# Gates and branch products with tokens on partitions, and residual parts made by GpSimd, in a two-block float32 transformer kernel

### Which function is being tuned?

```python
h = rms_norm(x, g_mix_pre)
proj = h @ w_in
aq, ak, av, hq, hf, hi, hg, gate_a, gate_b = split(proj)
y_attn = sliding_window_attention(rotary(aq), rotary(ak), av, sinks)
y_hgrn = rms_norm(hgrn2_recurrence(hq, hf, hi), gnorm) * silu(hg)
merged = (sigmoid(gate_a) * (y_attn @ w_attn_branch)        # 2048 -> 2048 gates,
          + sigmoid(gate_b) * (y_hgrn @ w_hgrn_branch))     # 1024 -> 2048 branches
x = x + rms_norm(merged @ w_out, g_mix_post)                # residual "ffn"
h = rms_norm(x, g_ffn_pre)
x = x + rms_norm((silu(gate(h)) * up(h)) @ w_down, g_ffn_post)            # residual "ple"
e = (p @ w_ple_proj) * sigmoid(rms_norm(x, g_ple_pre) @ w_ple_gate)
x = x + rms_norm(e, g_ple_post)                                           # residual "mix2"
# second block: attention mixer of two kinds, then a convolved feed-forward, then a norm
```

### Which lines change?

Three things change. The groups `ga`, `wa`, `gb` and `wb` become quarters with the tokens on partitions: ScalarE takes the sigmoid straight out of the bank with the norm's root as its scale, VectorE multiplies by the branch product straight out of its bank, and the merged result is turned back by 32 transposes on TensorE and split into `XS`. `gb` now comes as four quarters ahead of all of `wb`. Next, at a joint the entries of chunks (`cross`, `enter`) run ahead of the batch's split (`URGENT`), and for the joint `mix2` VectorE's first steps stand in another order. Last, of the eight residual parts of each joint VectorE makes the first three and GpSimd the other five, in two instructions for each half of the tokens (scale, then add) in place of VectorE's fused one. The agenda also moves a few steps by some ticks.

```diff
+OWN_PARTS = 3
...
-    mix1 += [[whole("ga", n, "w_in", ("ga", n))] for n in range(NC)]
+    mix1 += [values("ga", q, "w_in") for q in range(4)]
     for f in range(2):
-        mix1 += [[whole("wa", n, "w_attn_branch", n, 0, 8)] for n in range(8 * f, 8 * f + 8)]
+        mix1 += [quarter("wa", q, "w_attn_branch", q, 0, 8) for q in (2 * f, 2 * f + 1)]
         mix1 += [[whole("hg", h, "w_in", ("hg", h))] for h in range(4 * f, 4 * f + 4)]
-    for n in range(NC + 1):
-        if n < NC:
-            mix1 += [[whole("gb", n, "w_in", ("gb", n))]]
-        if n:
-            mix1 += [[whole("wb", n - 1, "w_hgrn_branch", n - 1, 0, 8)]]
+    mix1 += [values("gb", q, "w_in") for q in range(4)]
+    mix1 += [quarter("wb", q, "w_hgrn_branch", q, 0, 8) for q in range(4)]
     mix1 += [quarter("wout", q, "w_out", q) for q in range(4)]
...
+         "ga": [(0, 1), (2, 7), (0, 1), (2, 7)], "wa": [(0, 1), (2, 7), (1, 7), (0, 2)],
+         "gb": [(2, 7), (0, 1), (2, 7), (0, 1)], "wb": [(2, 7), (0, 1), (2, 7), (0, 1)],
...
+        def part_made(name, c):
+
+            s = step_of(c)
+            return added if s < OWN_PARTS else filled, (name, s)
...
+            def merge(g):
+
+                yield 3
+                for k in range(2):
+                    b = 5 + k
+                    clear(b)
+                    for m in range(2):
+                        on.wait_ge(t_dve, (g.g, m))
+                        for x in range(2):
+                            c = 4 * g.q + 2 * k + x
+                            t = eng.transpose(bank[b][:, T * x + P * m:T * x + P * m + P], XT[:, m, c * P:(c + 1) * P], ident)
+                    t.then_inc(crossed.next(("merged", g.q, k)), 1)
+                    free[b] = [(ready, ("merged", 4 * g.q + 2 * k))]
...
+        URGENT |= {t for n in CROSS for t in CROSS[n]}
...
+            def quarter_of_gates(g):
+
+                o = XT if g.kind == "ga" else gated
+                if g.kind == "gb":
+                    on.wait_ge(combined, (by["hg", 3].g, "on"))
+                on.wait_ge(n_dve, ("mix", "root"))
+                for m in range(2):
+                    if m:
+                        yield 1
+                    on.wait_ge(gemm, ("half", g.g, m))
+                    eng.activation(o[:, m, cut(g.q)], bank[g.banks[m]], ACT.Sigmoid, scale=roots_of("mix")[:, m:m + 1]).then_inc(
+                        t_act.next((g.g, m)), 1)
...
+            def quarter_of_branch(g):
+
+                o = XT if g.kind == "wa" else gated
+                gate = by["ga" if g.kind == "wa" else "gb", g.q]
+                for m in range(2):
+                    if m:
+                        yield 1
+                    part = o[:, m, cut(g.q)]
+                    on.wait_ge(gemm, ("half", g.g, m))
+                    on.wait_ge(t_act, (gate.g, m))
+                    tt(part, part, bank[g.banks[m]], ALU.mult).then_inc(t_dve.next((g.g, m) if g.kind == "wa" else (g.g, "gated", m)), 1)
+                    if g.kind == "wb":
+                        on.wait_ge(t_dve, (g.g, "gated", m))
+                        x = XT[:, m, cut(g.q)]
+                        tt(x, x, part, ALU.add).then_inc(t_dve.next((g.g, m)), 1)
...
+                if name == "mix2":
+                    for m in range(2):
+                        product(m)
+                    sum_of_half(n, 0, (g.g, "square", 0))
+                    gain(0)
+                    sum_of_half(n, 1, (g.g, "square", 1))
+                    root_of_half(n, 0)
+                    gain(1)
+                    root_of_half(n, 1)
+                    for s in range(2):
+                        for m in range(2):
+                            make(s, m)
...
-                    for s in range(3, len(STEPS)):
-                        if parts_at[s] == tick:
-                            for m in range(2):
-                                make(s, m)
...
+            def make_rest(name):
+
+                n, _, _ = ENDS[name]
+                for s in range(OWN_PARTS, len(STEPS)):
+                    a, b = STEPS[s]
+                    q = (b - 1) // QUARTER
+                    last = by[{"ffn": ("wout", q), "ple": ("down1", (q, 2)), "mix2": ("ple", q) if q < 3 else ("proj", 3)}[name]]
+                    for m in range(2):
+                        on.wait_ge(n_dve, (n, "root", m))
+                        on.wait_ge(t_dve, (last.g, m) if name == "ffn" else (last.g, "gain", m))
+                        eng.tensor_scalar(Y[:, m, a:b], Y[:, m, a:b], roots_of(n)[:, m:m + 1], None, ALU.mult).then_inc(
+                            filled.next((name, s, "scaled", m)), 1)
+                    for m in range(2):
+                        on.wait_ge(filled, (name, s, "scaled", m))
+                        t = eng.tensor_tensor(XT[:, m, a:b], XT[:, m, a:b], Y[:, m, a:b], ALU.add)
+                    t.then_inc(filled.next((name, s)), 1)
```

More of the change, by code:

```diff
@@ L198, in units_of @@
     return (n + UT - 1) // UT
-TILES_OF = {"hf": 1, "hq": 2, "wa": 1, "hg": 2, "gb": 1, "wb": 1, "gate1": 2, "value1": 1,
+TILES_OF = {"hf": 1, "hq": 2, "hg": 2, "gate1": 2, "value1": 1,
             "misc": 2, "aq": 1, "uv": 1, "gate2": 3, "value2": 2}
@@ L224, in __init__ @@
                 for k, g in enumerate(s):
+                    if g.kind == "hg" and g.i in (0, 4):
+                        ring = 0 if g.i == 0 else 1
                     if g.kind in ("hi", "bv"):
@@ L227, in __init__ @@
                         ring += 1
+                    elif g.kind == "o0":
+                        own = self.by["bv", 1].banks[0]
+                        g.banks = (own, 7) if g.q % 2 == 0 else ((own + 1) % 3, (own + 2) % 3)
                     elif g.kind in BANKS:
@@ L423, in program @@
         Y = region(0, 2 * D).rearrange("p (m n) -> p m n", m=2)
+        gated = region(0, 2 * D).rearrange("p (m n) -> p m n", m=2)
         pbuf = region(4096, 2 * T).rearrange("p (c t) -> p c t", c=2)
@@ L479, in program @@
         squared, spread = signal("squared"), signal("spread")
-        rooted, root, added = signal("rooted"), signal("root"), signal("added")
+        rooted, root = signal("rooted"), signal("root")
+        added, filled = signal("added"), signal("filled")
         placed = signal("placed")
@@ L521, in step_of @@
             return [a <= P * c < b for a, b in STEPS].index(True)
+        def part_made(name, c):
+            s = step_of(c)
+            return added if s < OWN_PARTS else filled, (name, s)
         BEFORE = {n: e - g.last - 1 for n, (_, g, e) in ENDS.items()}
-        def made_at(name, s):
-            _, g, e = ENDS[name]
-            return g.last + s - 3 if s - 3 <= BEFORE[name] else e + STEPS[s][0] // P - 4
         def entered_at(name, c):
@@ L541, in piece_of @@
             return [a <= c < b for a, b in PIECES].index(True)
-        ROOT_OF = {"hf": "mix", "hq": "mix", "hi": "mix", "ga": "mix", "hg": "mix",
-                   "gb": "mix", "gate1": "ffn", "value1": "ffn", "misc": "mix2", "iq": "mix2", "kv": "mix2",
+        ROOT_OF = {"hf": "mix", "hq": "mix", "hi": "mix", "hg": "mix",
+                   "gate1": "ffn", "value1": "ffn", "misc": "mix2", "iq": "mix2", "kv": "mix2",
                    "aq": "mix2", "bq": "mix2", "bk": "mix2", "bv": "mix2", "gate2": "ffn2", "value2": "ffn2"}
@@ L619, in cross @@
                     else:
-                        on.wait_ge(added, (name, step_of(c)))
+                        on.wait_ge(*part_made(name, c))
                     for m in range(2):
@@ L635, in turn @@
             def turn(g):
-                yield TURN[g.i] + 3 - (g.last + 1)
+                yield TURN[g.i] + (5 if g.i == 2 else 3) - (g.last + 1)
                 for k, _ in enumerate(a_turned[g.i]):
                     if k and g.i == 2:
-                        yield TURN[g.i] + 5 - (g.last + 1)
+                        yield TURN[g.i] + 7 - (g.last + 1)
                     b = 7 if g.i == 2 else 5 + k
@@ L862, in tensor @@
                     agenda.at(g.last + 1, turn(g))
+                elif g.kind == "wb":
+                    agenda.at(g.last, merge(g))
                 elif g.kind == "misc":
@@ L869, in tensor @@
             for name in ("mix", "ffn", "mix2", "ffn2"):
-                agenda.at(NORM_AT[name] + 2, spread_root(name))
+                agenda.at(NORM_AT[name] + (5 if name == "mix" else 2), spread_root(name))
             agenda.at(TABLE, table())
@@ L928, in consumed @@
                 by_act, by_dve = (t_act, (g.g, m)), (t_dve, (g.g, m))
-                if g.kind in ("ple", "hi", "bv") or g.kind == "down1" and g.i[1] == 0 or g.kind == "proj" and g.q < 3:
+                if g.kind in ("ple", "hi", "bv", "ga", "gb") or g.kind == "down1" and g.i[1] == 0 or g.kind == "proj" and g.q < 3:
                     return [by_act]
@@ L1052, in quarter_of_heads @@
                 for k, o in enumerate(a_turned[g.i]):
-                    yield at + 4 + (2 * k if g.i == 2 else k) - g.last
```

(75 more changed lines are left out.)

### What did one profiled run look like?

How to read it: one execution, slowest core, us unless ns; L and a number is a source line. 1 busy time by engine, 2 the same in 40 slices (tenths; PEclk the granted TensorE clock), 3 DMA queues, 4 the chain that set the end, 5 groups by cost and what they waited for, 6 DMA issues and landing times.

```text
span 2697.9 us, 39773 instructions
## 1 busy us (share of the span) xinstructions
PE 2662.9 (99%) x14234; PEld 2269.1 (84%) x14234; DVE 1924.4 (71%) x3685; ACT 1548.3 (57%) x3044; POOL 17.5 (1%) x36
## 2 busy tenths in 40 slices
PE   9999999999999999999999999999999999999998
PEld 7888897888888888888887788987888888888887
DVE  6877778775777467657756678666688858866885
ACT  7674545565655555545556565555566646655664
POOL 0000000000000000000000000000000000000000
PEclk9999999999999999999999999999999999999999
DMA  8454545657566666666655555545656666656665
GB/s 276 147 165 149 169 142 177 217 187 226 181 188 188 205 207 188 184 198 188 188 184 168 162 159 173 165 141 162 182 178 190 186 196 187 189 187 194 188 193 157
DMA packets 136820, 493.08 MB, mean 183 GB/s; under 512 B 15704, under 2 KB 16216, under 8 KB 135856
## 3 DMA queue, kind: packets, MB, share of 16 engines
q1 hardware_dynamic: 134064, 479.98, 57.7%
q0 software_dynamic: 2272, 10.31, 1.2%
q10 hardware_dynamic: 288, 0.26, 0.0%
HBM read 488.37 MB, written 4.21 MB: 183 GB/s over the span
## 4 chain that ended last, share of the span: by engine, by line
PE 93%; DVE 3%; ACT 1%; DMA 1%; issue 1%; SPq 0%; DVEq 0%; ACTq 0%
PE bank L583 92%; DMA raw<-in_ws_mix 1%; DVE lo L1542 1%; DVE X L1545 0%; ACT hi L1020 0%; PE bank L622 0%; ACT sq_t L1112 0%; DVE arena L1545 0%; DVE arena L1542 0%; DVE arena L2177 0%; DVE XS L1545 0%; DVE u_t L1542 0%; PE bank L682 0%; ACT arena L1455 0%; PE bank L814 0%
## 5 line engine op out<-in xcount | busy, mean ns | idle before, releaser
L1542 DVE TENSOR_TENSOR lo<-raw,hi 128x512 fp32r<-128x512 f32 x1804 | 1233.6, 690 | 720.1 <-ACT hi L1020 652.4
L1020 ACT CAST hi<-raw 128x512 fp32r<-128x512 f32 x1804 | 1108.9, 620 | 917.8 <-PE bank L583 897.2
L583 PE MATMUL bank<-XS,hi 128*128 128x512 f32 x4272 | 1179.0, 397 | 4.3 <-DVE XS L1545 2.7
L583 PEld LDWEIGHTS bank<-XS,hi 128*128 128x128 f32 x4272 | 731.3, 189 | 110.7 <-issue 5.8
L583 PEld LDWEIGHTS bank<-XS,lo 128*128 128x128 f32 x4272 | 655.6, 189 | 91.2 <-DVE lo L1542 0.4
L583 PE MATMUL bank<-XS,lo 128*128 128x256 f32 x4272 | 680.5, 281 | 0.0
L583 PE MATMUL bank<-hi,HS 128*128 128x512 f32 x1696 | 472.2, 390 | 1.3 <-DVE u_t L1542 1.3
L583 PEld LDWEIGHTS bank<-hi,HS 128*128 128x128 f32 x1696 | 316.7, 188 | 66.9 <-issue 2.4
L583 PE MATMUL bank<-lo,HS 128*128 128x512 f32 x848 | 278.3, 389 | 0.2 <-DVE lo L1542 0.2
L583 PE MATMUL bank<-hi,XS 128*128 128x512 f32 x960 | 271.6, 397 | 4.2 <-DVE XS L1545 3.6
L583 PEld LDWEIGHTS bank<-hi,XS 128*128 128x128 f32 x960 | 178.0, 190 | 44.4 <-issue 5.2
(11 more groups left out here) (191 smaller groups left out, 1135.8 us busy)
## 6 DMA issues: line engine op xcount, KB each, us to landing
raw<-in_ws_ffn SPq DMA_DIRECT2D x528, 512.0 KB, 3.8
raw<-in_ws_mix SPq DMA_DIRECT2D x338, 512.0 KB, 3.6
raw<-in_ws_ple SPq DMA_DIRECT2D x35, 512.0 KB, 3.9
arena<-in_gains POOLq DMA_DIRECT2D x4, 1024.0 KB, 6.8
arena<-in_xt SPq DMA_DIRECT2D x8, 256.0 KB, 5.7
X<-in_xt POOLq DMA_DIRECT2D x1, 2048.0 KB, 10.4
t5rows<-t5row POOLq DMA_DIRECT2D x8, 256.0 KB, 5.3
out<-arena SPq DMA_DIRECT2D x8, 256.0 KB, 2.8
```

Source lines behind the costliest of these rows:

```text
L583: return eng.matmul(o, l, r, start=start, stop=stop, skip_group_check=True)
L1020: eng.copy(hi[:, b % SPL, :], raw[:, u % RAW, part * BW:(part + 1) * BW]).then_inc(halved.next(b), 1)
L1542: return eng.tensor_tensor(o, a, b, op)
```

### What were the times without the change?

| | before |
|---|---|
| median of 3 runs | 2698.54 us (2697.69 to 2699.17) |
| profiled execution: time / span | 2699.74 us / 2697.9 us |
| TensorE busy | 2662.9 us, 99% |
| VectorE busy | 1924.4 us, 71% |
| ScalarE busy | 1548.3 us, 57% |
| GpSimd busy | 17.5 us, 1% (36 instructions, all that are listed are DMA issues) |
| chain of waits that ended last, by engine | TensorE 93%, VectorE 3%, ScalarE 1%, DMA 1%, issue 1% |

### What was predicted before the run?

TensorE, busy throughout at clock 1.00, was taken as the bound where the change acts. Terms of -8.7 - 4.5 + 4.5 - 2.5 gave about -11 us: 2687 us predicted, range 2679 to 2698.

### Did it help?

The edit hardly moved the run time (-0.19%).

The changed kernel takes 2694.24 us (median, 2691.16 to 2696.94) beside 2698.87 us of the kernel before in the same measurement: the ratio is 0.9981, with a 95% interval of 0.9974 to 0.9988. The medians differ by 4.6 us, where about 11 us were forecast; the time lies inside the range.

A forecast was written before the change was run, and what follows sets the result against it.

The forecast's parts named there:

- TensorE's work per batch: In the four branch matrices, 192 batches going from 1.395 us (weights stationary) to 1.350 us (tokens stationary) remove 8.7 us.
- The transposes: 32 added TensorE transposes of 272 ns: 8.7 us without overlap, estimated at about 4.5 us because records overlap.
- The waits: TensorE's waits: 4.5 us for VectorE to empty a bank at the gated branches removed, 2.5 us gained at joints.
- The joints: At three block joints TensorE waits 11.7 us for X and XS, mostly for the first part; 2.5 us counted gained.
- The way to the other side: At three joints GpSimd's 4.8 us a part against TensorE's 2.8 costs about 30 us, near 2717 us; slower 0.14.
- twice VectorE's time a pass: At the joints, GpSimd's likelier speed: some 3 us a part, hidden by the lead it has.

### Why was the prediction right in direction and wrong in size?

The main cause of the measured outcome: the tokens on partitions shortened TensorE's own work as forecast, but the change's new schedule made TensorE wait longer in three places (at the merge, which turns the merged result back to features on partitions, at the second block's output, and at the first heads), and that took back most of the gain: three stretches of the stream lost 14.0 us (3.8 of them the transposes, which were forecast) of the 19.4 that the others won. With the merge two ticks later, the first norm's steps at their old ticks and two banks swapped, all three of which only change when or where the same work is done, the kernel took 2681.70 us, ratio 0.9933 (0.9919 to 0.9946) against the kernel before, where the change as it was made has 2694.24 us and 0.9981 (0.9974 to 0.9988).

Two misses partly cancelled: the waits that nobody counted cost more than the whole gain that is left, and the joints of the blocks gave 8.0 us more than was counted. With the 2.5 us counted there the profiled execution would have been about 2.5 us longer than that of the kernel before and not 5.5 us shorter (an estimate from these numbers). So the right direction, and the time inside the range, are in part luck.

**TensorE's work per batch: right.** The forecast took 1.395 us for a batch with weights stationary and 1.350 with tokens stationary, 8.7 us over 192 batches. The gate quarters of the changed kernel run at 1.351 us a batch (242 records in 54.5 us, six a batch).

**The transposes: right in size.** 4.5 us were estimated for the 32 new ones. The 174 ns a record named beside it would make 5.6 us, so the 4.5 was not worked out from it. Measured, 0.87 us for six, with 0.27 for one, makes 0.12 us each and 3.8 us in all. The Trainium skill ("TensorE: Matmul & The Clock Gate", Part 4: PE-mode transpose) gives about 275 ns for one of 128x128 in bf16 in a kernel; the 272 ns here, in float32, agree, though in a row each adds less than half of that.

**The waits: the step that failed.** The sum had 7.0 us of waits removed, 4.5 at the gated branches and 2.5 at the joints, and put the waits that the new order adds at nothing, without a reason. TensorE's waits went from 25.4 to 23.7 us, 1.7 less. The step listed what the change takes away and did not walk the new order for what it makes wait:

- Each of the four merges begins its transposes before VectorE has added the second half of the tokens: four waits of 0.99 us. With the merge two ticks later they are gone, and the stretch from the last branch product to the residual is 4.9 us shorter.
- In the second block's output the last quarter of the first half of the features empties bank 0 last, and the next quarter begins in it: a wait of 2.57 us. The change had given these quarters other banks; a wait of 1.3 us that the kernel before had earlier in the output is gone with that. With the two banks swapped that stretch is 3.4 us shorter, the lower clock behind the wait included.
- The root of the first norm now spreads in the tick in which the first heads are transposed, and the last heads are transposed two ticks later: the waits there grow from 3.0 to 4.2 us. With the old ticks and the clock at 1.00 the stretch takes as long as before; with the new ones 1.25 us more, and up to 4.4 in the profiles in which the clock fell as well. That the ticks make it fall is not shown, as it fell once with the old ones too.
- At the gated branches 1.8 us of the 4.5 stayed, now for the weights' lower half (`lo`) and not for the bank.

**The joints: won by more than forecast, and not by GpSimd.** 2.5 us were counted, on the ground that most of the waiting there is for the first part; that was misread, as the longest wait for `XS`, 3.2 us, ended 12 us behind the first transposes of its joint. The three joints are 10.5 us shorter. TensorE's waits there fell from 11.4 to 6.6 us. Part of the rest goes with the clock. Around the second and third joint (us, PE busy (records), clock, DMA share, GB/s), in the kernel before, behind waits of 3.2 and 3.9 us:

```profile
1425.00:1450.00 25.00, 21.30 (x88) 0.86 0.44 132
1525.00:1550.00 25.00, 20.74 (x90) 0.86 0.34 109
```

and in the changed one:

```profile
1425.00:1450.00 25.00, 23.27 (x111) 1.00 0.46 147
1525.00:1550.00 25.00, 22.69 (x118) 0.93 0.38 121
```

At the second joint 0.14 of 25 us is about 3.5 of its 5.4 us (an estimate); with the output's two banks swapped the clock was 0.93 there in the profile, and that joint won 4.0 us and not 5.4. At the third joint the clock decides less: with the merge later, and with the entries of chunks behind the split, it was 1.00 there, and the joint was no shorter (3.3 us won, with a wait of 1.6 us for GpSimd, and 4.3, beside 4.3 with 0.93).

With all residual parts back on VectorE the joints are still 10.1 us shorter and the kernel takes 2693.4 us, so in the sum GpSimd brought nothing that can be measured: it won 1.7 us at the second joint and lost 1.1 at the first. With the entries of chunks behind the split again the joints are still 8.2 us shorter. What is left for the third joint, by elimination, is the new order of the first steps there, on VectorE and on ScalarE; it was not undone alone, and the other two were undone one at a time. The traces fit it: VectorE's two products there start 2.8 us apart in the kernel before and 0.95 us apart in the changed one, and the first transposes wait 1.3 us where they waited 3.9.

**The way to the other side: its price was right, its consequence not.** The rival to the forecast was that TensorE would wait for GpSimd's parts at every joint. It took 1.2 us for each of GpSimd's instructions, 4.8 us for a part beside 2.8 us in which TensorE crosses two chunks, and 30 us over three joints. The rows of GpSimd in the changed kernel (busy us, mean ns):

```profile
L2393 POOL TENSOR_SCALAR arena<-arena,cols 128x256 f32<-128x256 f32 x24 | 29.3, 1231 | 511.6 <-DVE cols L1732 511.5
L2397 POOL TENSOR_TENSOR X<-X,arena 128x256 f32<-128x256 f32 x24 | 21.5, 913 | 0.0
...
L2393 POOL TENSOR_SCALAR arena<-arena,cols 128x384 f32<-128x384 f32 x6 | 7.4, 1244 | 0.0
L2397 POOL TENSOR_TENSOR X<-X,arena 128x384 f32<-128x384 f32 x6 | 6.4, 1090 | 0.0
```

A part of 256 columns takes 2 x 1.23 + 2 x 0.91 = 4.3 us. But TensorE waited for GpSimd only once in the profiled execution, for 1.3 us (twice, 3.0 us together, with the merge later). The timelines of GpSimd and TensorE at the first joint show why (the first and the last part, and TensorE's transposes of the chunks):

```profile
685.64 2.17 POOL L2393 TENSOR_SCALAR arena<-arena,cols 128x256 f32<-128x256 f32 x2
687.78 1.88 POOL L2397 TENSOR_TENSOR X<-X,arena 128x256 f32<-128x256 f32 x2
...
704.64 2.42 POOL L2397 TENSOR_TENSOR X<-X,arena 128x384 f32<-128x384 f32 x2
```

```profile
689.04 0.38 PE L631 MATMUL bank<-cst,X 128*128 128x128 f32 x2
690.67 0.38 PE L631 MATMUL bank<-cst,X 128*128 128x128 f32 x2
...
703.97 0.38 PE L631 MATMUL bank<-cst,X 128*128 128x128 f32 x2
707.11 0.44 PE L631 MATMUL bank<-cst,X 128*128 128x128 f32 x2 [1.34 <-POOL X L2397]
```

TensorE crosses a chunk in 1.63 us, not 1.4, as the transposes stand between the batches; two chunks take 3.3 us, so GpSimd falls back by 1.0 us a part and not by 2. The forecast's own 3 us a part was too low, and the lead hid the 4.3 all the same, but for that one wait. It also starts with a lead, since VectorE's three parts feed the first five chunks. Five parts take 21.4 us, and only the last comes late.

GpSimd's work also slows VectorE's, which takes back part of the relief. The splits of a batch between 685 and 707 us, at the first joint, in the changed kernel and in the one before (count, busy us, mean ns):

```profile
L1576 DVE TENSOR_TENSOR lo<-raw,hi 128x512 fp32r<-128x512 f32 x15 | 12.9, 877 | 2.6 <-ACT hi L1046 2.5
```

```profile
L1542 DVE TENSOR_TENSOR lo<-raw,hi 128x512 fp32r<-128x512 f32 x15 | 10.2, 691 | 3.5 <-ACT hi L1020 3.5
```

With all parts on VectorE they take 691 ns as well.

The forecast called twice VectorE's time a pass likelier for GpSimd. For the addition that is right: 913 ns beside 426 ns (median) of an addition of 128x256 on VectorE in the kernel before. The Trainium skill ("GPSIMD Engine Reference", 4.1 Engine selection) says the same of two-input operations, about twice as slow; it calls one-input operations roughly line-rate, and the scale here took 1231 ns, 2.6 times the 480 ns of VectorE's fused scale and add, and 914 ns at the least, so the measurement decides. Most of these times are beside a busy VectorE.

### What carries over to other kernels?

Where one engine is busy 99% of the time, count the instructions of its own that a new form saves, and then walk the new order for every new place in which that engine meets a result of another one: which half is written last, which bank is reused next, at which tick the producer is really done. Three such places cost about 9.6 us here (4.9, 3.4 and 1.25), twice what the change gained in all, and each took an edit of a tick or of a bank. Relieving an engine that is off the chain (39 us less on VectorE) wins nothing unless a wait on the chain ends with its work.

### What did the runs show of the hardware that was not expected?

- A wait can cost more than its length. Around waits of about 2 us the granted clock fell to the lower level in some executions and not in others: the same start of the program had 0.91 over 20 us in two windows of one profile and 1.00 in another, which made the same stretch of the program, about 200 us long, differ by 3.1 us. The times of the changed kernel spread over 5.8 us, and they go with the clock: the five fastest executions (2691.16 to 2693.06 us) have a mean clock of 0.998, the slowest (2696.94 us) 0.996.
- GpSimd's work slows VectorE's. While GpSimd worked, VectorE's split of a batch took 877 ns in the mean at the first joint and not 691, and single ones up to 1.23 us. GpSimd's own instructions of one shape differ too, for a reason that is not shown: scaling 256 columns took 914 to 1877 ns. So the close means of 1231 ns for 256 columns and 1244 for 384 do not say that the columns hardly matter: the least are 914 and 1238 ns, and for adding 721 and 1006 ns.
